# Expert loop of a two-stream layer: the order of the gate and up products, and where the first gathers are issued

**Profiler page.** How to read it: one execution, slowest core, us unless ns; L and a number is a source line. 1 busy time by engine, 2 the same in 40 slices (tenths; PEclk the granted TensorE clock), 3 DMA queues, 4 the chain that set the end, 5 groups by cost and what they waited for, 6 DMA issues and landing times.

```text
span 2881.4 us, 30740 instructions
## 1 busy us (share of the span) xinstructions
PE 2703.9 (94%) x12700; PEld 1270.0 (44%) x12700; DVE 878.4 (30%) x1649; ACT 458.9 (16%) x958; POOL 107.4 (4%) x109
## 2 busy tenths in 40 slices
PE   7999889999999999999969999999799979999999
PEld 3544354444444445665533444444456533333333
DVE  5534441038874102246150000000124442222222
ACT  2121130001010002115131111111121321111110
POOL 1000000000000000000001111111000000000000
PEclk9999999999999999999989999999999989999999
DMA  8503302044665421110047999999711037999996
GB/s 319 194 22 126 128 1 97 32 161 174 238 230 219 161 85 48 51 48 26 30 161 300 397 396 393 399 401 399 248 59 59 15 131 319 416 415 410 417 415 258
DMA packets 155853, 604.78 MB, mean 210 GB/s; under 512 B 12080, under 2 KB 80304, under 8 KB 97344
## 3 DMA queue, kind: packets, MB, share of 16 engines
q1 hardware_dynamic: 144624, 574.52, 51.1%
q0 software_dynamic: 9696, 25.33, 3.1%
q10 hardware_dynamic: 1456, 3.86, 0.4%
HBM read 592.12 MB, written 14.70 MB: 211 GB/s over the span
## 4 chain that ended last, share of the span: by engine, by line
PE 70%; issue 15%; DMA 8%; DVE 5%; ACT 2%; SPq 0%; POOL 0%; DVEq 0%; POOLq 0%; ACTq 0%
PE ps L1683 69%; DMA expert_sums_x<-W 6%; DMA ring<-in_w_in 2%; ACT W L846 1%; DVE stat L1255 1%; DVE W L1656 0%; ACT W L859 0%; PE ps L2277 0%; PE ps L1689 0%; DVE stat L1253 0%; DMA h_rows_c<-W 0%; PE ps L2234 0%; DVE XC L1373 0%; PE ps L1815 0%; DVE prods L1099 0%
## 5 line engine op out<-in xcount | busy, mean ns | idle before, releaser
L1683 PE MATMUL ps<-HT,ring 128*128 128x512 f32 (+1 forms) x2128 | 860.4, 565 | 14.0 <-DMA ring<-in_w_in 6.6
L1683 PE MATMUL ps<-W 128*64 128x512 f32 (+7 forms) x3000 | 607.8, 503 | 37.6 <-ACT W L859 22.2
L1683 PEld LDWEIGHTS ps<-HT,ring 128*128 128x128 f32 x2128 | 405.3, 191 | 458.9 <-issue 443.1
L1683 PE MATMUL ps<-ring,W 128*64 128x512 f32 (+3 forms) x3168 | 471.9, 492 | 5.0 <-issue 2.7
L1683 PEld LDWEIGHTS ps<-W 128*64 128x64 f32 (+4 forms) x3000 | 241.2, 138 | 355.3 <-issue 322.2
L1683 PE MATMUL ps<-W,ring 128*128 128x512 f32 (+2 forms) x736 | 325.3, 601 | 10.4 <-DMA ring<-in_w_in 5.5
L1683 PEld LDWEIGHTS ps<-ring,W 128*64 128x64 f32 (+2 forms) x3168 | 171.5, 126 | 284.5 <-issue 255.6
L1099 DVE CUSTOM_DVE_ANT_0 prods<-ring,cond,pcol 128x1024 f32<-128x1024 f32 x208 | 266.8, 1283 | 35.2 <-DMA ring<-in_w_ada_first 15.7
L1683 PEld LDWEIGHTS ps<-W,ring 128*128 128x128 f32 (+2 forms) x736 | 137.4, 187 | 194.7 <-issue 191.6
L1373 DVE SCALAR_TENSOR_TENSOR XC<-ps,mod,XC 128x512 f32<-128x512 f32 (+1 forms) x128 | 90.6, 717 | 355.3 <-PE ps L1683 321.8
L1566 DVE TENSOR_TENSOR W<-ps,W 128x512 f32<-128x512 f32 (+1 forms) x32 | 17.9, 558 | 521.6 <-PE ps L1683 521.6
(11 more groups left out here) (209 smaller groups left out, 1401.0 us busy)
## 6 DMA issues: line engine op xcount, KB each, us to landing
ring<-in_w_gate SPq DMA_DIRECT2D x139, 1024.0 KB, 10.1
ring<-in_w_up SPq DMA_DIRECT2D x75, 1024.0 KB, 8.5
W<-in_w_up SPq DMA_DIRECT2D x64, 1024.0 KB
W<-in_w_down SPq DMA_DIRECT2D x64, 1024.0 KB, 8.1
HT<-in_w_down SPq DMA_DIRECT2D x64, 1024.0 KB, 11.0
ring<-in_ada_w SPq DMA_DIRECT2D x48, 1024.0 KB, 7.4
ring<-in_w_in SPq DMA_DIRECT2D x30, 1024.0 KB, 7.7
ring<-in_w_ada_rest SPq DMA_DIRECT2D x16, 1024.0 KB, 6.4
```

The lines of the kernel that those rows point to most:

```text
L1683: ins = nc.tensor.matmul(o, l, r, start=start, stop=stop)
```

**Old kernel.**

- time, median of 3 runs: 2888.89 us (2886.48 to 2889.21)
- the profiled execution: 2883.19 us
- its span: 2881.4 us
- TensorE matmul busy: 2703.9 us (94%)
- VectorE busy: 878.4 us (30%)
- ScalarE busy: 458.9 us (16%)
- HBM, mean over the span: 211 GB/s
- first matmul of the expert loop of this layer starts at: 1519.79 us
- matmuls of 1520 to 2058 us: busy 536.74 us of 538.00

**Computes.**

```python
def expert_choice_ffn(h, w_router, w_gate, w_up, w_down):
    B, n, D = h.shape
    cap = EC_CAPACITY_FACTOR * n // N_EXPERTS
    logits = jnp.einsum('bnd,de->bne', h, w_router).astype(jnp.float32)
    aff = jax.nn.softmax(logits, axis=-1)
    g, idx = lax.top_k(aff.transpose(0, 2, 1), cap)
    xs = jax.vmap(lambda hb, ib: hb[ib])(h, idx)
    a = jnp.einsum('becd,edf->becf', xs, w_gate)
    u = jnp.einsum('becd,edf->becf', xs, w_up)
    y = jnp.einsum('becf,efd->becd', jax.nn.silu(a) * u, w_down)
    y = y * g[..., None].astype(y.dtype)
    return jax.vmap(lambda yb, ib: jnp.zeros((n, D), yb.dtype).at[ib.reshape(-1)].add(yb.reshape(-1, D)))(y, idx)
```

**Patch.** Both streams' affinities are copied out of PSUM before the search of `x`. The row numbers, the bank, and the semaphore are now one per stream: those of `x` are made and its gather issued before `c` is searched. In the loop the order of products becomes G of `x`, U of `x`, G of `c`, U of `c`. The slots of both products are given back by the `c` products.

```diff
-            b.add((i, "idx"))
+            for j, s in enumerate(sets):
+                b.add((i, "idx"), 1)
+                b.at[((i, "idx"), s)] = b.at.pop(((i, "idx"), 0))
...
-                for m, s in (("G", "x"), ("G", "c"), ("U", "x"), ("U", "c"), ("T", "x"), ("XT", "x"), ("T", "c"),
+                for m, s in (("G", "x"), ("U", "x"), ("G", "c"), ("U", "c"), ("T", "x"), ("XT", "x"), ("T", "c"),
                              ("Y", "x"), ("Y", "c"), ("XT", "c")):
...
-            pool.wait_ge(*me.next("idx_ready"))
             pool.wait_ge(S["rows_stored"], 16 * AC)
             def gather(e):
                 for j, s in enumerate(SETS[0]):
+                    if e == 0:
+                        pool.wait_ge(*me.next(f"idx_ready_{s}"))
...
-                    act.wait_ge(*me.next("idx_ready"))
+                    for s in sets:
+                        act.wait_ge(*me.next(f"idx_ready_{s}"))
...
-                        dve.wait_ge(*me.full((i, "aT"), j))
-                        b = me.bank((i, "aT"), j)
-                        v.tensor_copy(aff, b[0:NE, 0:n]).then_inc(me.freed((i, "aT"), j), 1)
+                        if j == 0:
+                            for j2, s2 in enumerate(sets):
+                                a2, n2 = SET[s2]["at"], SET[s2]["tok"]
+                                dve.wait_ge(*me.full((i, "aT"), j2))
+                                b = me.bank((i, "aT"), j2)
+                                v.tensor_copy(AT[:, a2:a2 + n2], b[0:NE, 0:n2]).then_inc(me.freed((i, "aT"), j2), 1)
                         dve.wait_ge(*me.read((i, "aT"), j))
...
-                    dve.wait_ge(*me.full((i, "idx")))
-                    b = me.bank((i, "idx"))
-                    for j, s in enumerate(sets):
-                        v.tensor_scalar(IDX[:, j, :], b[:, j * NE:(j + 1) * NE], float(SET[s]["parts"]),
-                                        iota[:, CAPX + j:CAPX + j + 1], ALU.mult, ALU.add).then_inc(me.stepped(), 1)
-                    v.tensor_copy(GATE, b[:, 2 * NE:4 * NE].rearrange("p (a e) -> p a e", a=2)).then_inc(
-                        me.freed((i, "idx")), 1)
-                    dve.wait_ge(*me.read((i, "idx")))
-                    dve.wait_ge(*me.steps())
-                    dve.sem_inc(S["idx_ready"], 1)
+                        dve.wait_ge(*me.full((i, "idx"), s))
+                        b = me.bank((i, "idx"), s)
+                        v.tensor_scalar(IDX[:, j, :], b[:, 0:NE], float(o["parts"]), iota[:, CAPX + j:CAPX + j + 1],
+                                        ALU.mult, ALU.add).then_inc(me.stepped(), 1)
+                        v.tensor_copy(GATE[:, j, :], b[:, NE:2 * NE]).then_inc(me.freed((i, "idx"), s), 1)
+                        dve.wait_ge(*me.read((i, "idx"), s))
+                        dve.wait_ge(*me.steps())
+                        dve.sem_inc(S[f"idx_ready_{s}"], 1)
...
-                pe.wait_ge(*me.next("a_ready", len(sets)))
                 if i == 0:
...
+                    for j, s in enumerate(sets):
+                        pe.wait_ge(*me.next("a_ready"))
...
-                        for k in range(4):
-                            last = nc.tensor.transpose(b[:, k * NE:(k + 1) * NE], TOPR[:, k, :], ident[0:NE, 0:NE])
+                        for k in range(2):
+                            last = nc.tensor.transpose(b[:, k * NE:(k + 1) * NE], TOPR[:, 2 * k + j, :], ident[0:NE, 0:NE])
...
-                    for s in sets:
-                        pe.wait_ge(*me.read((i, "first", "XT", s)))
...
-                            xs = lambda s: F["XS" + s][e]
-                            product(e, 0, "G", xs, lambda s: [((i, 1 - e, "XT", s), 0, e == 0)])
-                            product(e, 1, "U", xs, lambda s: ())
+                            for s in sets:
+                                turned = ((i, 1 - e, "XT", s), 0, e == 0)
+                                product(e, 0, "G", s, F["XS" + s][e], [turned])
+                                product(e, 1, "U", s, F["XS" + s][e])
...
-                            product(e, 2, "Y", lambda s: F["AT" + s][0], lambda s: [((i, e, "T", s), 0, False)])
+                            for s in sets:
+                                product(e, 2, "Y", s, F["AT" + s][0], [((i, e, "T", s), 0, False)])
```

More of the change, by code:

```diff
@@ L414, in build @@
                  "a_ready tok_ready sel_ready fin_ready out_stored dve_step kb_ready "
-                 "rows_stored gathered_x0 gathered_x1 gathered_c0 gathered_c1 scattered_x scattered_c idx_ready "
+                 "rows_stored gathered_x0 gathered_x1 gathered_c0 gathered_c1 scattered_x scattered_c idx_ready_x idx_ready_c "
                  "sums_loaded0 sums_loaded1 sums_loaded2 sums_loaded3 sums_loaded_c").split()
@@ L2160, in _ @@
                     by_tokens(k)
-                pe.wait_ge(*me.next("a_ready", len(sets)))
                 if i == 0:
-                    for bank_free, count in me.free((i, "idx")):
-                        pe.wait_ge(bank_free, count)
-                    b = me.bank((i, "idx"))
-                    for k in range(4):
-                        last = nc.tensor.transpose(b[:, k * NE:(k + 1) * NE], TOPR[:, k, :], ident[0:NE, 0:NE])
-                    last.then_inc(me.fills((i, "idx")), 1)
+                    for j, s in enumerate(sets):
+                        pe.wait_ge(*me.next("a_ready"))
+                        for bank_free, count in me.free((i, "idx"), s):
+                            pe.wait_ge(bank_free, count)
+                        b = me.bank((i, "idx"), s)
+                        for k in range(2):
+                            last = nc.tensor.transpose(b[:, k * NE:(k + 1) * NE], TOPR[:, 2 * k + j, :], ident[0:NE, 0:NE])
+                        last.then_inc(me.fills((i, "idx"), s), 1)
                     def token_parts0(s, bank, lhs, rhs, first, last_):
@@ L2183, in across, with product @@
                         last.then_inc(me.fills((i, e, what, s)), 1)
[L2185 to L2201, removed]
+                    def product(e, m, what, s, src, after=()):
+                        for bank_free, count in me.free((i, e, what, s), after=after):
+                            pe.wait_ge(bank_free, count)
+                        b = me.bank((i, e, what, s))
+                        n = SET[s]["n"]
+                        for kc in range(DC):
+                            if kc % 2 == 0:
+                                w = tile((i, e, "w"), 2, D, 4 * m + kc // 2)
+                            c0 = kc % SBX[s] * P + kc // SBX[s] * n
+                            last = token_parts0(s, b, src[:, c0:c0 + n], w[:, kc % 2, :], kc == 0, kc == DC - 1)
+                            if s == "c" and kc % 2 == 1 and kc < DC - 1:
+                                last.then_inc(me.used_up((i, e, "w"), 4 * m + kc // 2), 1)
+                        last.then_inc(me.fills((i, e, what, s)), 1)
+                        if s == "c":
+                            spent.append(((i, e, "w"), 4 * m + 3))
                     for s in sets:
@@ L2238, in _ @@
                     continue
+                pe.wait_ge(*me.next("a_ready", len(sets)))
                 for bank_free, count in me.free((i, "posT")):
```

**After the run.** New time over old: 0.9935, so faster.

The changed kernel took 2868.18 us, median of 4 runs (2866.33 to 2873.09), against 2887.79 us (2886.48 to 2889.21) for the kernel before: a ratio of 0.9935 with a 95% interval of 0.9917 to 0.9952, so 19.6 us faster. In a second comparison, with more runs of both, it was 10.7 us (see the first experiment).

A forecast was written before the change was run, and what follows sets the result against it. The prediction took a late store to bound the entry and TensorE the loop. Its terms, 5.2 us at the entry and 1.6 us in the loop, summed to 6.8 us, giving 2882.1 us, range 2878.5 to 2887.5.

The forecast's parts named there:

- The bound of the loop: Expert loop: TensorE sets the pace, busy 33.52 of 33.60 us per expert, though the DMA share is 1.02 too.
- The store at the entry: Loop entry: the last h_rows_c store releases the first gather; copying both affinities first starts c's gather 5.2 us earlier.
- What follows it up to the first product is the same as before: Entry, from c's gather to the first product: unchanged, so the loop too starts 5.2 us earlier.
- The early gather of x: Entry: x's gather, some ten microseconds earlier, is worth nothing, since TensorE waits for both before its first product.
- I take half, 1.6: Loop: two cheaper stream changes per expert at 0.10 us give up to 3.2 us over 16 experts; half is taken.
- The way to a slower kernel: Loop: late gate slots make TensorE wait for weights, 0.6 us per expert, giving 2893.3 us; chance of slower 0.08.
- the loop's term: Loop: the 1.6 us gain forecast from cheaper changes of stream, half of up to 3.2 us.

The follow-up runs named there:

- the first experiment: The changed kernel again with no edit, 10 runs, against 31 runs of the kernel before: 2872.90 us, ratio 0.9960 (0.9946 to 0.9974).

**Why the prediction fell short.**

**The main cause.** The change made the kernel faster by two effects. At the entry of the expert loop the first product starts 6.1 us earlier: a store of c's rows no longer waits behind the search of x (4.5 us), and with the row numbers made per stream less stands behind the last of them (1.6 us). In the loop two changes between the 64-column and the 32-column form of matmul fall away per expert, on an engine that is busy more than 99.7% of the time: the four gate and up products take 20.93 us in place of 21.22, 0.29 us for each of 16 experts, 4.6 us in all. (The loop of the two traces differs by 5.4 us; 0.4 of it is a shorter wait between the turns and the down product, 0.4 a shorter stretch at the lower clock in the first expert.) Each part was measured alone: the entry's changes alone made the kernel 7.1 us faster, the new order alone 4.2 us, both together 10.7 us on the same chip. The forecast was 6.8 us; the first comparison had shown 19.6 us, of which the part beyond 10.7 did not come again.

**The bound of the loop: right.** The forecast said that TensorE sets the pace in the loop. After the change it is busy 33.22 of 33.25 us per expert.

**The store at the entry: right in mechanism and in size.** The forecast said that the last store of c's rows holds back the first gather, that copying both affinities first frees it, and that c's row numbers set the entry instead, with c's gather 5.2 us earlier. With the copies moved alone, the entry shrank by 4.5 us and GpSimd's wait ended with the row numbers. With the split by stream too, c's gather started 27.27 us after the turning of the affinities in place of 32.40, 5.1 us earlier.

**"What follows it up to the first product is the same as before": wrong, 0.9 us.** From c's gather to the first product it was 5.03 us before and 4.08 after. About 0.3 us of that lies between the gather and the turning of c's rows, with x's rows gathered six microseconds earlier. The larger part, 0.66 us, lies behind the last turn: the first product followed it after 1.22 us before and after 0.56 us in the changed kernel. The change took out TensorE's wait for ScalarE's copies of both streams in front of the loop, and the forecast left that out. The three traces without this wait show 0.56 us each; the four with it, the kernel with only the new order and the one with only the early copies among them, show 1.10 to 1.25. No run took the wait out alone, so that it is the cause is argued from the code and these gaps. The early gather of x, which the forecast called worth nothing because TensorE waits for both, belongs to this: x's copy is long done when c's rows are turned.

**"I take half, 1.6": the failed step.** The forecast had read 0.10 us at one change of stream from the spacing of two half products, taken two of them per expert for possibly cheaper, 3.2 us, and then halved the sum for doubt. The new order was worth 0.29 us per expert, 4.6 us, so this term was 3.0 us too small. About half of that is the halving: with the new order alone an expert took 33.30 us against 33.59, and a kernel with six more changes of form per expert took 34.45, so a change is not free. The rest is the price. It measured 0.145 us per change for the two that fell away and 0.14 for the six that were added, not 0.10. The half product that served as the yardstick, 3.46 us, was itself the first behind a change: in the middle of x's gate product seven pairs of weight loads take 3.00 us (1623.97 to 1626.97), which makes 3.43 us for eight, and 3.56 us is 0.13 more than that.

The weight loads show where such changes cost something: behind each one they stood idle for 0.81 us (to the 32-column form) or 0.41 us (to the 64-column form), against 0.28 in the steady row of the 64-column form. They do not give the price: the 0.81 us are 0.53 more than the steady 0.28, while the change from x to c at which they stand cost 0.13. The doubt that was halved away could have been settled in the kernel before: its ten transposes in front of the down product (1611.12) go to three banks in one unbroken row of loads, so a change of bank alone opens no gap.

The Trainium skill, TensorEngine Tiling (Array Packing), section Key Properties, states: "Changing tiling mode (not just tile) drains the TensorE". The weight loads of these traces agree: gaps at each change of form, none at the change of bank between two products of one form.

**The way to a slower kernel: did not come.** The forecast feared that slots given back about 7 us later, eight at once, would leave TensorE short of weights. The slots did come back so: the transfers of the gate weights go out 15.2 us after the start of an expert in place of 8.3, and those of the up weights right behind them. They also waited longer in line: in the loop, from 1553 to 2020 us, the median from issue to landing of the up weights in the ring went from 8.1 us to 13.3. But no wait of TensorE for weights appeared, so the lead of the slots was enough.

**What stays open.** The first comparison, with four runs of each kernel, gave 19.6 us (interval 14 to 24), a second one, with 10 runs of the changed kernel and 31 of the kernel before, 10.7 us (7.5 to 15.6). The traces hold 10 to 11.5. Single executions of the kernel before spread from 2880.0 to 2895.6 us on one chip and go with the mean granted clock (2882.4 us at 0.980, 2890.9 at 0.976), and in one trace of a slower execution the granted clock was lower at 100 to 200 us, 1300 us ahead of the change. The first comparison's medians, 2887.79 and 2868.18 us, both lie inside the spread of their kernels in the second, the one above its median there, the other at its fast end. That the 9 us between the two comparisons were such scatter is likely but not shown: of the first comparison only one execution of the changed kernel, its slowest, is there as a trace. The forecast of 6.8 us is short of both; against the second it is short by 3.9, about the 3.0 us of the loop's term and the 0.9 us at the entry.

**What to carry to other kernels.**

On an engine that never idles, count the changes of matmul form per iteration. The idle time of the weight loads shows where they are; their price is the time of a product that holds a change less that of one in the steady rhythm, not less that of its neighbour, which may hold a change too. Then order the work so that products of one form stand together. Where a late store or load holds an entry, look for the small copy that frees its bank or buffer: here one of 0.41 us, moved ahead of a long serial search, gave 4.5. When the first of two inputs comes earlier and the second sets the time, count what is left behind the second, and look in the diff for waits that were taken out with it.

**What the hardware showed that was not expected.**

- A change between the 128x64 and the 128x32 form of fp32 matmul cost TensorE 0.14 to 0.145 us at a granted clock of 1.00 (0.86 us per expert for six more of them in the kernel with products in halves, 0.29 us for two fewer in the changed kernel), and the gap in front of the weight loads was twice as long to the 32-column form (0.81 us) as to the 64-column form (0.41 us).
- In a loop whose DMA share is 1.02, eight transfers of 1 MB could be issued in one row in place of twice four, and the up weights in the ring land 5 us later at the median (13.3 us in place of 8.1), without one wait of TensorE.
- The same kernel's executions on one chip differ by up to 15.6 us, more than the whole effect of this change, and the faster ones tend to have the higher mean granted clock: 0.980 against 0.976 went with 8.5 us.
